# Two weight blocks of the first FFN product, done in two halves of columns in passes 1 to 3

**Profile.** The page is one execution under the profiler, slowest core; times in us unless marked ns, Lnnn a source line. Parts: engine busy times, 40 slices in busy tenths (PEclk is TensorE's granted clock), DMA queues, the critical chain, the costliest instruction groups (busy, mean ns, idle before and its releaser), DMA issues.

```text
span 2226.6 us, 54191 instructions; the slowest of 8 cores (2204.1 to 2226.6 us)
## 1 busy us (share of the span) xinstructions
PE 1725.3 (77%) x21400; PEld 925.7 (42%) x21400; DVE 1004.6 (45%) x1485; ACT 1009.7 (45%) x2134; POOL 485.6 (22%) x579
## 2 busy tenths in 40 slices
PE   2857776489799767789699767879699767769698
PEld 1336653244344335534244335533344245524243
DVE  2685515324422864435342864434342865325331
ACT  3856533334424745544343745444334745435331
POOL 1451141014100431113200431113110421111300
PEclk9879988689899989989799979989799979989899
DMA  5340158577685532186696432276696333175585
GB/s 117 65 79 4 30 98 157 112 158 137 132 147 110 102 58 46 36 154 127 136 168 145 98 58 50 41 145 133 133 175 139 73 58 60 35 161 116 109 147 118
DMA packets 89702, 232.04 MB, mean 104 GB/s; under 512 B 40112, under 2 KB 54448, under 8 KB 74063
## 3 DMA queue, kind: packets, MB, share of 16 engines
q0 software_dynamic: 33840, 171.39, 44.9%
q1 hardware_dynamic: 55615, 57.18, 9.1%
HBM read 375.26 MB, written 15.27 MB: 175 GB/s over the span
## 4 chain that ended last, share of the span: by engine, by line
PE 54%; DVE 13%; ACT 11%; issue 10%; DMA 8%; POOL 2%; SPq 1%; DVEq 0%; ACTq 0%; POOLq 0%
PE psall L472 16%; PE psall L836 11%; PE psall L860 10%; DMA SH<-xu 4%; PE psall L794 3%; PE psall L549 2%; PE psall L569 2%; PE psall L520 2%; DMA wball<-w_wide 2%; PE psall L819 1%; DVE SH L1302 1%; DVE SH L1506 1%; DMA xu<-x_p 1%; DVE SH L1313 1%; DVE SH L1317 1%
## 5 line engine op out<-in xcount | busy, mean ns | idle before, releaser
L472 PE MATMUL psall<-hT,wball 128*128 128x512 bf16 (+2 forms) x2320 | 479.2, 365 | 3.2 <-issue 1.5
L472 PEld LDWEIGHTS psall<-hT,wball 128*128 128x128 bf16 x2320 | 202.9, 103 | 242.1 <-issue 61.8
L836 PE MATMUL psall<-SH 128*128 128x512 bf16 (+1 forms) x1280 | 239.7, 350 | 5.5 <-ACT SH L1190 5.5
L860 PE MATMUL psall<-SH 128*128 128x512 bf16 (+1 forms) x1088 | 237.5, 379 | 0.0
L1347 DVE TENSOR_TENSOR SH<-psall,SH 128x512 bf16<-128x512 f32 x161 | 106.7, 688 | 196.2 <-ACT SH L987 181.4
L836 PEld LDWEIGHTS psall<-SH 128*128 128x128 bf16 x1280 | 109.7, 100 | 131.0 <-issue 17.5
L860 PEld LDWEIGHTS psall<-SH 128*128 128x128 bf16 (+1 forms) x1088 | 105.9, 98 | 130.2 <-issue 5.9
L1514 DVE TENSOR_TENSOR SH<-psall,SH 128x512 bf16<-128x512 f32 (+1 forms) x160 | 91.7, 595 | 132.3 <-ACT SH L1203 132.3
L794 PE MATMUL psall<-SH 128*64 128x512 bf16 x1024 | 132.9, 418 | 21.9 <-DMA SH<-xu 21.9
L1203 ACT ACTIVATE SH<-psall 128x512 f32<-128x512 f32 (+1 forms) x160 | 80.1, 521 | 141.2 <-PE psall L836 139.2
L990 ACT CAST SH<-psall 128x512 bf16<-128x512 f32 x161 | 96.0, 603 | 72.7 <-PE psall L549 72.7
(11 more groups left out here) (220 smaller groups left out, 3054.0 us busy)
## 6 DMA issues: line engine op xcount, KB each, us to landing
SH<-w_wide POOLq DMA_DIRECT2D x64, 1024.0 KB, 11.5
wball<-w_wide POOLq DMA_DIRECT2D x56, 1024.0 KB, 9.8
wball<-w_narrow POOLq DMA_DIRECT2D x52, 512.0 KB, 10.0
SH<-taps POOLq DMA_DIRECT2D x32, 512.0 KB, 7.5
xu<-x_p SPq DMA_DIRECT2D x24, 512.0 KB, 7.5
SH<-xu SPq DMA_DIRECT2D x64, 135.5 KB, 6.7
gain<-gains SPq DMA_DIRECT2D x16, 512.0 KB, 6.5
y_p<-SH SPq DMA_DIRECT2D x16, 512.0 KB, 2.7
```

Source lines behind the costliest of these rows:

```text
L472: m = P.matmul(psb[bs[si]][:, 0:c1 - c0], lhsT=w[:, k, oc * 128:(oc + 1) * 128], rhs=rhs[:, k, c0:c1], start=(k == 0), stop=(k == nk - 1))
L836: m = P.matmul(psb[k][:, 0:c1 - c0], lhsT=w[:, kc, oc * 128:(oc + 1) * 128], rhs=h2T[:, kc, c0:c1], start=(kc == 0), stop=(kc == KC - 1))
L860: m = P.matmul(psb[ks[b]][0:r, :], lhsT=aT[:, fg * 8 + f, b * 128:b * 128 + r], rhs=w[:, f, :], start=(fg == 0 and f == 0), stop=(fg == 3 ...
```

**Timings so far.**

| what | value |
|---|---|
| time, median of 3 runs | 2232.92 us (2229.55 to 2234.31) |
| profiled execution, its own time | 2227.68 us |
| span of the slowest core in the profile | 2226.6 us (cores 2204.1 to 2226.6) |
| TensorE matmul busy | 1725.3 us, 77% |
| VectorE, ScalarE busy | 1004.6 us and 1009.7 us, 45% each |
| GpSimd busy | 485.6 us, 22% |
| mean granted clock of TensorE, slowest core | 0.901 of full |

**Reference program.**

```python
D_MODEL = 1024; D_FF = 4096
def _rms_norm(x, g):
    xf = x.astype(jnp.float32)
    y = xf * lax.rsqrt(jnp.mean(xf * xf, axis=-1, keepdims=True) + RMS_EPS)
    return (y * g).astype(x.dtype)
...
    merged = gate_a * o_a + gate_b * o_b
    return merged @ w_out, new_buf, h[:, -1], s_new.astype(wkv.dtype)
...
    x = x + _rms_norm(m, post_mix_g)
    h2 = _rms_norm(x, pre_ffn_g)
    f = jnp.square(jax.nn.relu(h2 @ w_ff_up)) @ w_ff_down
    x = x + _rms_norm(f, post_ffn_g)
```

**Modification.** In passes 1 to 3 the order of `wout` gets two steps. U0 stands between N2 and T2, U1 between N3 and T3. Step U does one weight block of `up` (0 in U0, 1 in U1) for columns 0 to 255, that is row blocks 0 and 1: four groups of 8 matmuls over 256 columns, four relus and four products. In `up` these two weight blocks are then done for columns 256 to 511 only. Since the results go into `aT` while h2 of later row blocks is still held in `hbs`, `hbs` moves to other addresses. Pass 0 keeps its order.

```diff
--- before.py
+++ after.py
@@ -331,7 +331,7 @@
 
 
     X1 = at3(2304, 5, D, F32)
-    hbs = several(22784, 4, D, BF16)
+    hbs = [at(o, D, BF16) for o in (93184, 95232, 131584, 133632)]
     xin = [xs[0], xs[1], at(48384, D, F32), at(52480, D, F32), at(34304, D, F32)]
     jk = several(97280, 5, D, F32)
     h2T, rtmp = at3(117760, KC, 576, BF16), several(126976, 2, 576, F32)
@@ -421,7 +421,8 @@
     def wout_order(p):
 
 
-        for step in ("M0", "M1", "N0", "M2", "N1", "T0", "M3", "T1", "N2") + (("M4",) if p == 0 else ()) + ("T2", "N3", "T3") + (("N4", "T4") if p == 0 else ()):
+        head = ("M0", "M1", "N0", "M2", "N1", "T0", "M3", "T1", "N2")
+        for step in head + (("M4", "T2", "N3", "T3", "N4", "T4") if p == 0 else ("U0", "T2", "N3", "U1", "T3")):
             yield step[0], int(step[1])
 
     NORM_AT = {3: 0, 4: 1, 5: 2, 6: 3}
@@ -824,6 +825,19 @@
                     for kc in range(KC):
                         m = P.transpose(out=bfv(k)[:, kc * 128: kc * 128 + r], in_=hbs[b % 4][0:r, kc * 128:(kc + 1) * 128], identity=identb[0:r, 0:r])
                     m.then_inc(*done("pe.h2T", p, b))
+                elif step == "U":
+                    for x in range(2):
+                        q.wait_ge(*on("act.h2T", p, x))
+                    up_half(p, b, 0)
+
+        def up_half(p, i, x):
+            q.wait_ge(*wready("up", p, i))
+            w, si = wt("up", p, i), ("low", 0)[x]
+            for oc in range(4):
+                k = bank(ALL, ("up", p, i, oc, si), ("dve.aT", p, i, oc, si))
+                for kc in range(KC):
+                    m = P.matmul(psb[k][:, 0:256], lhsT=w[:, kc, oc * 128:(oc + 1) * 128], rhs=h2T[:, kc, x * 256:x * 256 + 256], start=(kc == 0), stop=(kc == KC - 1))
+                m.then_inc(*done("pe.mm", "up", p, i, oc, si))
 
         def up_part(p, i, parts):
             q.wait_ge(*wready("up", p, i))
@@ -840,7 +854,10 @@
             for b in range(nblk(p)):
                 q.wait_ge(*on("act.h2T", p, b))
             for i in range(8):
-                up_part(p, i, range(len(segs(p))))
+                if p > 0 and i < 2:
+                    up_half(p, i, 1)
+                else:
+                    up_part(p, i, range(len(segs(p))))
                 if p + 1 < NPASS and i in NORM_AT:
                     norm_block(p + 1, NORM_AT[i])
 
@@ -1188,8 +1205,19 @@
                 elif step == "T":
                     q.wait_ge(*on("pe.h2T", p, b))
                     A.copy(out=h2T[:, :, b * 128: b * 128 + r], in_=bfv(BANK[("h2T", p, b)]).rearrange("p (k c) -> p k c", k=KC)[:, :, 0:r]).then_inc(*done("act.h2T", p, b))
+                elif step == "U":
+                    up_half(p, b, 0)
 
         taken = {}
+
+        def up_half(p, i, x):
+            c0, si = x * 256, ("low", 0)[x]
+            for oc in range(4):
+                q.wait_ge(*on("pe.mm", "up", p, i, oc, si))
+                if (oc % 2, c0) in taken:
+                    q.wait_ge(*on(*taken[oc % 2, c0]))
+                A.activation(out=rtmp[oc % 2][:, c0:c0 + 256], in_=psb[BANK[("up", p, i, oc, si)]][:, 0:256], func=AF.Relu).then_inc(*done("act.relu", p, i, oc, si))
+                taken[oc % 2, c0] = ("dve.aT", p, i, oc, si)
 
         def up_part(p, i, parts):
             sg = segs(p)
@@ -1504,6 +1535,14 @@
                 elif step == "N":
                     rstd(r, st[0:r, so + 5:so + 6], ("x1", p, b))
                     V.scalar_tensor_tensor(out=hbs[b % 4][0:r, :], in0=X1[0:r, b, :], scalar=st[0:r, so + 5:so + 6], in1=gain[0][0:r, :], op0=ALU.mult, op1=ALU.mult).then_inc(*done("dve.h2", p, b))
+                elif step == "U":
+                    up_half(p, b, 0)
+
+        def up_half(p, i, x):
+            c0, si = x * 256, ("low", 0)[x]
+            for oc in range(4):
+                q.wait_ge(*on("act.relu", p, i, oc, si))
+                V.tensor_tensor(out=aT[:, i * 4 + oc, c0:c0 + 256], in0=psb[BANK[("up", p, i, oc, si)]][:, 0:256], in1=rtmp[oc % 2][:, c0:c0 + 256], op=ALU.mult).then_inc(*done("dve.aT", p, i, oc, si))
 
         def up_part(p, i, parts):
             sg = segs(p)
```

**Forecast.** TensorE was taken to wait for the norm chain of row blocks 2 and 3. Per pass 6.9 us leave, less 0.5 to 1 us delay: 6 to 6.5 us, three times 18 to 20, giving 2214 us, range 2205 to 2225.

**After the run.** The kernel now needs 0.83% less time.

The changed kernel takes 2214.63 us (2210.68 to 2215.29, 4 runs) against 2233.61 us of the kernel before (2229.55 to 2236.14, 4 runs). The ratio is 0.9917, with a 95% interval from 0.9901 to 0.9932, and the predicted time was 2214 us. The profiled execution has its slowest core at 2209.6 us, core 6.

A forecast was written before the change was run, and what follows sets the result against it.

The forecast's parts named there:

- the FFN stage waited for the norm chain: Pass 1: TensorE idle 6.61 us before block 2's transposes, 4.35 us before block 3's, 1.54 us before the first FFN product.
- 6.9 us per pass would leave the path: Gaps before the transposes of row blocks 2 and 3: at full clock both early halves fit, saving 6.9 us per pass.
- the delay of the chain: Norm chain of row blocks 2 and 3: eight relus and eight products queued in its engines cost 0.5 to 1 us per pass.
- a first half at a mixed clock: First early half, before block 2's transposes: if about 5 us long, these and what follows come about 1 us later.
- The way to a slower kernel that was named: Early and remaining halves all at low clock: chain back about 4.4 us, blocks end 2 us later per pass; slower chance 0.04.

**Why the prediction was right, and what it had wrong.**

The main cause: TensorE idled 6.6 and 4.4 us per pass while the norms of row blocks 2 and 3 were worked out, and half of two weight blocks, 6.9 us of products that needed only row blocks 0 and 1, now runs in these gaps. The stretch from the first FFN product to the second fell from 58.14 to 50.59 us per pass. With the same cut but both halves left behind the chain it took 58.34 us and the kernel 1.0063 times the time before. With the early halves run and then done a second time it took 57.37 us, though the clock was as high as in the changed kernel. So the moved work makes the gain, 6.8 of 8.4 us per pass; the filled gaps and the higher clock give the other 1.5 us, and the cut and the buffers' new addresses nothing.

- That the FFN stage waited for the norm chain, and that 6.9 us per pass would leave the path, was right: 6.8 us did (57.37 us where the early work was done again, less 50.59).
- The term that was mis-sized is the delay of the chain. The prediction said "I take a delay of 0.5 to 1 us for the pass", because of eight more relus and products in the queues of ScalarE and VectorE and a first half at a mixed clock of about 5 us. ScalarE's copy indeed came later behind the transposes of row block 2, by 0.2 us: on core 0 in pass 1 it began 0.29 us after they ended (1083.66 against 1082.76 + 0.61), where it had been 0.09 us (1089.07 + 1.01 against this row of before):

```profile
1090.17 1.01 ACT L1190 COPY SH<-psall 128x1024 bf16<-128x1024 bf16 x1 [4.45 <-PE psall L825]
```

  But the first half ran at full clock, 3.65 us. The granted clock was 1.00 in the gaps where it had been 0.72 and 0.66, so two sets of transposes took 0.61 us instead of 1.01. The chain came out 0.73 us shorter. The remaining products ran at a higher clock too, though in 17 of 24 cases (cores and passes) the clock still fell for a short time as they began. A pass gained 8.4 us instead of the 6 to 6.5 forecast, 25.1 us instead of 18 to 20.
- One term was missing: what the change does to a stage that it does not touch. The recurrent stage of pass 2 became 8.4 us longer on the mean of the cores (150.7 to 159.1), and that of pass 3 2.4 us. TensorE stops there for up to 4.0 us inside runs of small products without a wait, and goes on 1.1 to 2.1 us after a block of its instructions has landed; such stops grew from 5.3 to 10.6 us in pass 2. The change adds 136 instructions per pass to TensorE. The kernel with the blocks cut in half but both halves left behind the chain has the same number, and its stage takes 159.2 us. With 120 more instructions ahead of the stage in each of passes 2 and 3, which makes 256 more than before in pass 2, the stage is back at 150.4 us and the kernel at 0.9887 of the time before. This shows that the length of TensorE's instruction stream ahead of the stage sets the loss, with or without early work. 182 of 183 such stops in six kernels stand 256 instructions, or a multiple of it, apart: 136 more instructions put other products of the stage at these places, and 256 more put the same products there again. That the forecast met the time so closely is luck: a gain put some 6 us too low and an unforeseen loss of some 6.5 us (25.1 us gained, 18.6 us left on the mean of the cores) cancel.
- The way to a slower kernel that was named, 2240 us by early halves at the low clock, did not come about: they took 3.65 and 3.66 us, the length at full clock.

What stays open is how much a stop costs. An offset of 136 instructions cost 8 us in pass 2; in pass 3 of the kernel with only the first block moved the offset is 138 and the stage is 2.1 us longer. So the offset alone does not give the size. The longest stops came while the DMA engines were busy, but no run changed that alone.

**What to carry to other kernels.**

If TensorE waits for a chain of norms on its last rows, look for products that need only the rows already finished. Here they were worth their full length, 6.8 us per pass, and 1.5 us more because gaps and low clock went. Judge a small change of a long unrolled program by its stages: here the stages that were touched gained 25 us in all, and a stage that was not touched took back some 11. Where a stage of many small products changes its length without cause, look for stops without a wait, see whether they lie a fixed number of instructions apart (256 here), and count the instructions ahead of the stage.

**What the runs showed of the hardware that was not expected.**

TensorE stops for up to 4.01 us in the middle of a group of 16 products of 64 columns, with no wait, while a block of its instructions arrives. Such stops stand at every 256th instruction of TensorE or not at all (182 of 183), each ends 1.1 to 2.1 us after a packet of instructions has landed, and most places of this kind have none. During the stop of 4.01 us a weight load held 68.7% of the DMA engines' time, and 76 of 88 stops over 2 us came with the engines more than half busy; that the load makes them long was not tried by itself. Adding 120 waits per pass that do nothing made the changed kernel faster, from a ratio of 0.9917 (0.9901 to 0.9932) to 0.9887 (0.9856 to 0.9917); the two intervals overlap, and the evidence lies in the stage, 159.1 against 150.4 us.
